# Attention of a decoder trunk: V units of two token tiles, rotation sums emitted one unit later, V units between K and Q, one block copy moved to ScalarE

## The diff under test

- A V unit covers two tiles of 128 tokens: 16 matmuls of 256 columns into the two halves of one bank, one copy of 512 columns by ScalarE. There are 8 such units per pair, not 16.
- The rotation's difference and sum are a step of their own ("sum"), emitted after the unit that follows the second half; the products have 8 buffers in place of 4. For pair 0 the sum proper is done by GpSimd.
- For pairs 1 and 2 the V units stand between those of K and Q; for pair 3 they stay at the end. In the K/V stage 6 V units (12 tiles) come first, the other two stand among K and Q.
- Of the block copy ScalarE takes bank 4 in addition to bank 5; VectorE keeps bank 3.
- The normalisation of a block is one step later at its root, "diff" is split in two steps that are emitted together, and the budgets of the filler differ by pair and place in a block.

```diff
-            if self.now[2] == KD:
+            if self.now[2] == (2 * KD if unit[0] == "V" else KD):
                 yield "done", unit, bank
...
+class Sums:
+
+
+    def __init__(self):
+        self.due = None
+
+    def after(self, steps):
+        for st in steps:
+            yield st
+            if st[0] == "done" and self.due:
+                yield self.due
+                self.due = None
+            if st[0] == "done" and st[1][0] in "KQ" and st[1][3] == 1:
+                self.due = ("sum",) + st[1][:3]
+
+
...
+
+
+SUMS = Sums()
+
+
 def kv_order():
 
     yield ("rope",)
     for kind in ("V", "K", "Q"):
         yield "w", kind, 0
-    f = Filler(proj_units(0, [("V", range(11))])[:-1], [0, 1, 2, 3])
+    f = Filler(proj_units(0, [("V", range(6))])[:-1], [0, 1, 2, 3])
     side = late_norm(4, 3) + n2(4, 3)
     for st in laid(f.flush(), side[:6] + [("lambda",)] + side[6:], ("done",), 2):
         yield st
     units = []
     for tb in range(NTB):
-        units += [("K", 0, tb, 0), ("K", 0, tb, 1)] + ([("V", 0, 11 + tb // 2)] if tb % 2 else [])
+        units += [("K", 0, tb, 0), ("K", 0, tb, 1)] + ([("V", 0, 6)] if tb == 2 else [])
     units.append(("end", "K", 0))
     for tb in range(NTB):
-        units += [("Q", 0, tb, 0), ("Q", 0, tb, 1)] + ([("V", 0, 13 + tb)] if tb < 3 else [])
+        units += [("Q", 0, tb, 0), ("Q", 0, tb, 1)] + ([("V", 0, 7)] if tb == 1 else [])
     units += [("end", "V", 0), ("end", "Q", 0)]
     f = Filler(units, [0, 1, 2, 3])
-    for st in f.flush():
+    for st in SUMS.after(f.flush()):
         yield st
+
+
+V_AFTER = {"K": (0, 1, 1, 2), "Q": (1, 1, 1, 1)}
+
+
+def next_units(p):
+
+    out = []
+    t = 0
+    for kind in "KQ":
+        for tb in range(NTB):
+            out += [(kind, p, tb, 0), (kind, p, tb, 1)]
+            for _ in range(V_AFTER[kind][tb]):
+                out.append(("V", p, t))
+                t += 1
+        out.append(("end", kind, p))
+    out.append(("end", "V", p))
+    return out
+
+
+OFFS = {'diff': 1, 'diff2': 1, 'sumsq': 2, 'root': 6, 'scale': 6, 'turn': 7}
+FILL = [(8.3, 1.95, 3.2), (7.5, 1.7, 1.5), (8.55, 1.2, 3.2), (4.0, 1.5, 1.5)]
...
-                f.units += proj_units(p + 1, [("K", range(NTB)), ("Q", range(NTB)), ("V", range(16))])
+                f.units += next_units(p + 1) if p + 1 < 3 else proj_units(3, [("K", range(NTB)), ("Q", range(NTB)), ("V", range(8))])
             else:
                 for tb in range(NTB):
                     yield "reload", tb
         if i + 1 < n:
             if ASTEPS[i + 1][0] != p:
-                for st in f.flush():
+                for st in SUMS.after(f.flush()):
                     yield st
             yield "s", i + 1
-        for st in f.emit((9.0 if kt == 0 else 1.7) if p < 3 else (4.0 if kt == 0 else 1.5)):
+        for st in SUMS.after(f.emit(FILL[p][0 if kt == 0 else 2 if kt == 4 * qb + 3 else 1])):
...
-                     (i + 6, ("scale", (h, qb))), (i + 7, ("turn", (h, qb)))]
+            todo += [(i + d, (name, (h, qb))) for name, d in OFFS.items()]
     rest = [st for due, st in todo]
...
                             fill(bank, v_sb if kind == "V" else turned, unit)
                     if kind == "V":
-                        t = unit[2]
-                        ins = matmul(PS(bank, 0, 256), XC[:, kc, t * 128:(t + 1) * 128], WP["V"][:, kc, :], kc == 0, kc == KD - 1)
+                        two, kv = divmod(kc, KD)
+                        t = 2 * unit[2] + two
+                        ins = matmul(PS(bank, 256 * two, 256 * two + 256), XC[:, kv, t * 128:(t + 1) * 128], WP["V"][:, kv, :],
+                                     kc == 0, kc == 2 * KD - 1, True)
                     elif kind == "O":
                         _, tb, mo = unit
...
                         q.wait_ge(ones_set, p % 2)
                         fill(3, o_lo, b)
-                        fill(4, o_lo, b)
+                        fill(4, o_hi, b)
...
-                        act(VVB[p % 2][:, t, :, 0:128], PS(bank, 0, 256).rearrange("p (a b) -> p a b", a=2), AF.Copy).then_inc(*v_sb.up(unit))
+                        act(VVB[p % 2][:, 2 * t:2 * t + 2, :, 0:128].rearrange("p t a b -> p (t a) b"),
+                            PS(bank).rearrange("p (a b) -> p a b", a=4), AF.Copy).then_inc(*v_sb.up(unit))
...
                             q.wait_ge(spilled[tb], 0)
+                    act(OSB[:, 3:6, :].rearrange("p a b -> p (a b)"), PS(4, 0, 387), AF.Copy)
                     act(OSB[:, 6:8, :].rearrange("p a b -> p (a b)"), PS(5, 0, 258), AF.Copy).then_inc(*o_hi.up(b))
...
                         cosr, sinr = ROPE[:, 0, ts(tb)], ROPE[:, 1, ts(tb)]
-                        ta, tc = TT4[tt % 4], TT4[(tt + 1) % 4]
+                        ta, tc = TT8[tt % 8], TT8[(tt + 1) % 8]
                         tt += 2
                         q.wait_ge(rope_in, 0)
                         q.wait_ge(proj_ps, unit)
-                        if held.get("rot"):
-                            q.wait_ge(rot, held["rot"])
                         if half == 0:
                             if unit == ("K", 0, 0, 0):
                                 q.wait_ge(mixed, (2, NFF - 1, NTB - 1))
                                 q.wait_ge(normed, (4, NTB - 1, "mix_norm1", KD - 1))
+                            old = order_of[(kind, p, tb)] - 2
+                            if old >= 0:
+                                q.wait_ge(rot, KQ[old])
+                                if KQ[old][1] == 0:
+                                    q.wait_ge(rot_hi, KQ[old])
                             tensor_tensor(ta, PS(bank), cosr, ALU.mult)
                             tensor_tensor(tc, PS(bank), sinr, ALU.mult).then_inc(*turned.up(unit))
-                            held["half"] = (ta, tc)
                         else:
                             tensor_tensor(ta, PS(bank), sinr, ALU.mult)
                             tensor_tensor(tc, PS(bank), cosr, ALU.mult).then_inc(*turned.up(unit))
-                            ac, as_ = held["half"]
-                            x = xx % 2
-                            xx += 1
-                            q.wait_ge(turned, unit)
-                            if xst_free[x]:
-                                q.wait_ge(rot_in[x], xst_free[x])
-                            tensor_tensor(XST[2 * x], ac, ta, ALU.subtract)
-                            tensor_tensor(XST[2 * x + 1], tc, as_, ALU.add).then_inc(*rot.up((kind, p, tb)))
-                            xst_free[x] = (kind, p, tb)
-                            held["rot"] = (kind, p, tb)
+                elif what == "sum":
+                    key = st[1:]
+                    n = order_of[key]
+                    a_cos, a_sin, b_sin, b_cos = TT8[4 * (n % 2):4 * (n % 2) + 4]
+                    q.wait_ge(turned, key + (1,))
+                    if n >= 2:
+                        q.wait_ge(rot_in[n % 2], KQ[n - 2])
+                    ins = tensor_tensor(XST[2 * (n % 2)], a_cos, b_sin, ALU.subtract)
+                    if key[1]:
+                        ins = tensor_tensor(XST[2 * (n % 2) + 1], b_cos, a_sin, ALU.add)
+                    ins.then_inc(*rot.up(key))
                 elif what == "copy":
                     b = st[1]
...
                             q.wait_ge(spilled[tb], 0)
-                    for g, (lo, hi) in enumerate(((0, 3), (3, 6))):
-                        ins = q.go(e.tensor_copy(OSB[:, lo:hi, :].rearrange("p a b -> p (a b)"), PS(3 + g, 0, 387)))
-                    ins.then_inc(*o_lo.up(b))
+                    q.go(e.tensor_copy(OSB[:, 0:3, :].rearrange("p a b -> p (a b)"), PS(3, 0, 387))).then_inc(*o_lo.up(b))
                 elif what == "diff":
                     b = st[1]
...
                     for t in range(4):
                         ins = tensor_scalar(OP[:, t, :], OSB[:, t, 0:128], dv("rcp", t), None, ALU.mult)
                     ins.then_inc(*epi.up(("n", b)))
+                elif what == "diff2":
+                    b = st[1]
+                    OP = OPS[BLOCKS.index(b) % 2]
                     q.wait_ge(epi, ("n", b))
                     for t in range(4):
...
+                elif what == "sum" and st[2] == 0:
+                    key = st[1:]
+                    n = order_of[key]
+                    q.wait_ge(turned, key + (1,))
+                    if n >= 2:
+                        q.wait_ge(rot_in[n % 2], KQ[n - 2])
+                    b_cos, a_sin = TT8[4 * (n % 2) + 3], TT8[4 * (n % 2) + 1]
+                    q.go(e.tensor_tensor(XST[2 * (n % 2) + 1], b_cos, a_sin, ALU.add)).then_inc(*rot_hi.up(key))
                 elif what == "wo":
                     q.wait_ge(rot, ("K", 3, NTB - 1))
...
-                    xx += 1
+                elif what == "sum":
+                    kind, p, tb = st[1:]
+                    x = order_of[(kind, p, tb)] % 2
                     dst = (KTB if kind == "K" else QTB)[p % 2]
                     q.wait_ge(rot, (kind, p, tb))
```

(37 more changed lines are left out.)

## The program it belongs to

```python
def shared_kv(h, kv_norm, w_kv, cos, sin):
    kv = (rmsnorm(h, kv_norm) @ w_kv).reshape(bsz, seq_len, N_HEADS, 2 * QK_DIM + V_DIM)
    k1 = apply_rope(kv[..., :QK_DIM], cos, sin)
    k2 = apply_rope(kv[..., QK_DIM:2 * QK_DIM], cos, sin)
    v = kv[..., 2 * QK_DIM:]
...
def apply_rope(t, cos, sin):
    t1, t2 = jnp.split(tf, 2, axis=-1)
    out = jnp.concatenate([t1 * c - t2 * s, t2 * c + t1 * s], axis=-1)
...
def diff_attn_layer(...):                     # N_HEADS = 8, QK_DIM = 64, V_DIM = 128
    q = (u @ w_q)...                          # rotated as k is
    # causal; two maps per head
    o = (softmax(q1 @ k1.T * scale) - lam * softmax(q2 @ k2.T * scale)) @ v
    o = rmsnorm(o, subln_g) * (1.0 - lambda_init)
    return o.reshape(bsz, seq_len, N_HEADS * V_DIM) @ w_o
```

## The kernel as it stood

| | before |
|---|---|
| time, median of 3 runs (lowest to highest) | 2785.94 us (2784.69 to 2829.51) |
| the profiled execution: its time, span of its slowest core | 2785.12 us, 2782.9 us |
| spans of the 8 cores | 2776.7 to 2782.9 us |
| busy over the span: TensorE, VectorE, ScalarE, GpSimd | 2616.2, 1357.7, 992.6, 321.8 us |
| chain of waits that ended last: TensorE, ScalarE, VectorE, issue | 79%, 8%, 7%, 3% |
| mean granted clock of the cores | 0.980 to 0.983 |

### Its profile

One profiled execution on the slowest core, in us unless ns is written; L12 is line 12 of the kernel. 1 busy time (PEld: TensorE's weight loads), 2 busy tenths in 40 slices (PEclk: granted clock), 3 DMA queues, 4 the chain that ended last, 5 costly groups with the idle time before them and its releaser, 6 DMA issues.

```text
span 2782.9 us, 34125 instructions; the slowest of 8 cores (2776.7 to 2782.9 us)
## 1 busy us (share of the span) xinstructions
PE 2616.2 (94%) x13624; PEld 1242.0 (45%) x13868; DVE 1357.7 (49%) x2308; ACT 992.6 (36%) x1844; POOL 321.8 (12%) x653
## 2 busy tenths in 40 slices
PE   7999999778799999999999999888888999999997
PEld 2444444333344444444444444455545544444443
DVE  2423434677744324457343256666565544343356
ACT  4111014688941110152101124367767762101124
POOL 0000000154400000000000000122222200000000
PEclk9999999989999999999999999999999999999999
DMA  7331252100213321404122215211113502223203
GB/s 169 50 57 16 38 83 39 31 1 1 31 16 58 49 40 26 64 1 61 27 42 46 38 39 145 66 35 32 23 28 71 139 1 36 37 35 53 31 15 121
DMA packets 63069, 131.49 MB, mean 47 GB/s; under 512 B 7616, under 2 KB 19264, under 8 KB 62784
## 3 DMA queue, kind: packets, MB, share of 16 engines
q0 software_dynamic: 32272, 84.95, 19.7%
q1 hardware_dynamic: 30640, 44.37, 5.0%
HBM read 189.05 MB, written 16.78 MB: 74 GB/s over the span
## 4 chain that ended last, share of the span: by engine, by line
PE 79%; ACT 8%; DVE 7%; issue 3%; SPq 1%; DMA 1%; POOL 1%; another core or an unknown queue 0%; DVEq 0%; ACTq 0%; POOLq 0%
PE ps L804 79%; ACT R L967 6%; DVE R L1138 3%; DVE R L1141 2%; ACT L967 2%; SPq L1514 1%; DVE R L1134 1%; DMA R<-xT 0%; DVE R L1317 0%; POOL R L1468 0%; DVE EC L1345 0%; DMA R<-R 0%; ACT ps L967 0%; DVE EC L1134 0%
## 5 line engine op out<-in xcount | busy, mean ns | idle before, releaser
L804 PE MATMUL ps<-R 128*128 128x512 bf16 (+4 forms) x13234 | 2558.9, 351 | 129.1 <-DVE R L1138 47.6
L804 PEld LDWEIGHTS ps<-R 128*128 128x128 bf16 (+1 forms) x13472 | 1207.6, 98 | 1455.3 <-issue 116.0
L967 ACT ACTIVATE R<-ps 128x512 bf16<-128x512 f32 (+6 forms) x1117 | 557.0, 542 | 1621.4 <-PE ps L804 1550.7
L1141 DVE TENSOR_TENSOR R<-R,ps 128x512 bf16<-128x512 f32 x352 | 241.7, 687 | 913.6 <-ACT R L967 912.7
L1138 DVE SCALAR_TENSOR_TENSOR R<-ps,R 128x512 f32<-128x512 f32 (+1 forms) x680 | 460.7, 684 | 180.2 <-PE ps L804 163.8
L967 ACT ACTIVATE R<-R 128x512 bf16<-128x512 f32 (+2 forms) x357 | 203.3, 612 | 109.6 <-DVE R L1138 87.5
L1138 DVE SCALAR_TENSOR_TENSOR R<-R,EC 128x512 bf16<-128x512 f32 (+3 forms) x392 | 219.1, 618 | 33.9 <-ACT R L967 32.8
L1378 POOL DMA_DIRECT2D R<-ffn_w_in x88 | 47.1, 537 | 1371.6 <-PE ps L804 1333.1
L1141 DVE TENSOR_TENSOR R<-ps,R 128x512 f32<-128x512 f32 x160 | 103.6, 684 | 93.9 <-PE ps L804 82.9
L1468 POOL TENSOR_TENSOR R<-R,EC 128x128 bf16<-128x128 bf16 x256 | 105.5, 429 | 375.6 <-ACT R L967 372.4
L1138 DVE SCALAR_TENSOR_TENSOR R<-ps,EC,R 128x511 f32<-128x511 f32 (+3 forms) x128 | 94.1, 746 | 52.4 <-PE ps L804 35.1
(11 more groups left out here) (34 smaller groups left out, 193.6 us busy)
## 6 DMA issues: line engine op xcount, KB each, us to landing
R<-ffn_w_in POOLq DMA_DIRECT2D x88, 512.0 KB, 6.3
R<-ffn_w_out POOLq DMA_DIRECT2D x88, 256.0 KB, 10.8
h_spill<-R SPq DMA_DIRECT2D x4, 2048.0 KB, 11.9
R<-R SPq DMA_DIRECT2D x256, 32.0 KB, 1.9
R<-h_spill SPq DMA_DIRECT2D x4, 2048.0 KB, 21.3
R<-xT SPq DMA_DIRECT2D x3, 2048.0 KB, 10.1
outT<-R SPq DMA_DIRECT2D x6, 1024.0 KB, 4.1
R<-rg_w_in POOLq DMA_DIRECT2D x2, 2048.0 KB, 26.7
```

The source lines that it names most:

```text
L804: return q.go(e.matmul(out, lhsT, rhs, start=first, stop=final, skip_group_check=shared))
L967: return q.go(e.activation(out, in_, func, bias=bias, scale=scale))
L1141: return q.go(e.tensor_tensor(out, in0, in1, op))
```

## Expected

TensorE was taken to set the time, busy 83 to 94%, losing time to waits for banks. Terms -12 - 6 - 3 + 4 - 4 = -21 us gave 2766 us, range 2748 to 2786.

## On the chip

The kernel needs nearly the same time, 0.39% less.

| | before | after |
|---|---|---|
| time (number of executions) | 2784.7 to 2785.9 us (3), median 2784.9 us | 2770.2 to 2776.6 us (5), median 2775.2 us |
| ratio | | 0.9961, 95% interval 0.9945 to 0.9977 |
| the profiled execution, span of its slowest core | 2782.9 us | 2773.4 us |
| spans of the 8 cores | 2776.7 to 2782.9 us | 2761.9 to 2773.4 us |
| busy over the span: TensorE, VectorE, ScalarE, GpSimd | 2616.2, 1357.7, 992.6, 321.8 us | 2631.1, 1333.7, 1001.1, 333.6 us |

The change makes the kernel faster by 0.4%, some 10 us.

The account below looks back on a forecast made before the run.

Parts of the forecast that it names:

- the handoff to the attention: Passage from K/V stage to attention: no term of its own; its waits counted in the rotation's 6.2 + 15.7 us.
- Later sums, and V spread between K and Q: K/V stage and attention: banks freed 1.3 us sooner and vector work spread, sparing 12 of 22 us of TensorE's waits.
- Moving one block copy to ScalarE: Block ends in attention: copying gains 0.2 us a block, the shorter VectorE queue more; 6 of 15 us spared.
- V copies of two tiles: V projection: about 126 copies of 386 ns become 64 of 600 ns; TensorE waits 3 us less for ScalarE.
- ScalarE's extra block copies: Long attention blocks: 31 copies of 0.5 us, 16 us, delay exponentials; V saves 10 us elsewhere; 4 us charged.
- Steadier work: K/V stage and attention: of 15 us lost to the granted clock, 4 us may come back.
- ScalarE at the block ends, and stores held back by later sums: Attention: 31 copies of 0.5 us land on the chain, later sums delay stores; +16 us, about 2795 us; no separate chance.

## Afterwards

### Why the prediction was wrong in size

**The main cause.** The kernel got faster by some 10 us because two gains outweigh two costs. The largest single gain is one that the prediction didn't name: the filler's new budgets, that is how many projection matmuls go between two attention steps. With the old budgets put back alone the kernel took 2782.7 us against 2775.2. The 31 blocks of queries after the first took 473.7 us against 465.0, and TensorE's waits in them came to 41.2 us against 32.6. The second gain is the reordering: with immediate sums, VectorE's copy of bank 4 and V units last put back together the kernel took 2784.5 us. The first cost is GpSimd's half of pair 0's rotation sums, which blocks the first causal masks (without it 2769.7 us). The second is that a V unit has two tiles (with single tiles 2768.9 us). Each part's worth is measured against the changed kernel, and they need not add. The differences of 5 to 6 us are smaller than the width of the ratios' intervals, and the kernel before itself moved by 3 us from one measurement to another; they rest on the single executions and on positions inside the profiles.

The forecast was a gain of about 20 us, to 2766 us; half of it came. The steps that failed are the handoff to the attention, which was put at nothing and cost 7.7 us, and the V units of two tiles, which were to save 3 us and cost about 6. Point by point:

- **Later sums, and V spread between K and Q, spare TensorE 12 of its 22 us of waits for the rotation's operations.** These waits fell from 21.9 to 13.3 us between 1680 and 2170 us, so by 8.6 and not 12, and for another reason than the step gave. With the sums emitted at once they did not rise (10.2 against 11.9 us, mean of the cores) and the kernel took 2775.2 us, as with them late. V between K and Q bought 2 to 4 us (2779.2 us without). The rest needs the budgets: with the old ones these waits were 23.4 us between 1790 and 2170 us, against 7.3.
- **Moving one block copy to ScalarE spares 6 of 15 us of the waits for VectorE's copy.** These waits fell from 15.0 to 4.2 us, which is more than forecast. But the move itself is only a part of that: with VectorE's copy put back alone they were 7.8 us, and the kernel took 2775.7 us. With the sums emitted at once they were 8.6 us as a mean of the cores, against 3.9, so it is here that the later sums act.
- **V copies of two tiles spare ScalarE 10 us, and TensorE 3 us of waiting for it. This step failed, sign included.** The row of 126 activations of 256 columns, from which it was reckoned, holds about as many exponentials of that width as V copies: there were 64 copies and are 32, and ScalarE's time for them fell from 24.8 to 19.2 us. Nor did TensorE gain by that: with single-tile units put back alone the kernel took 2768.9 us, 6 us less (10 less if each is compared with the kernel before measured beside it). TensorE's waits in the 31 blocks were 31.4 us with single tiles and 32.6 with pairs; the clock not granted was 9.4 us against 13.1. So the cost shows mostly as clock and only a little as waiting. What in the pairs brings it about stays open.
- **ScalarE's extra block copies delay exponentials: 4 us charged.** About this size: TensorE's waits for ScalarE rose from 7.5 to 12.1 us after 1790 us. But with the copy back on VectorE they were still 10.9 us, so only some 1 us of it is the copy; with single-tile V units they were 8.8.
- **Steadier work gives back 4 us of clock. In sum this failed.** The clock not granted (each interval at the half level, 1.2 of 2.4 GHz, counted by half its length, mean of the cores) came to 17.6 us before and 17.5 us after, from the first score matmul to the end of the last block of queries. In the 31 blocks after the first it fell by 3.1 us, from 16.2 to 13.1, much as forecast. In the handoff, up to the end of the first block, it rose by as much: it was 1.4 us before and 4.5 us after, where TensorE stood longest, and 0.1 us with the sums on VectorE. The Trainium skill, "TensorE: Matmul & The Clock Gate", section "What's actually happening", says that the throttled state is the default and activity releases it; the handoff's rows agree.
- **The handoff from K/V to attention was left out, and that omission cost most.** The forecast took the waits there as part of the rotation's 22 us to be reduced. In fact the first block of queries ended 7.7 us later (1783.0 against 1775.3 us) and TensorE stood 5.6 us for a causal mask. The diff gives GpSimd a sum that waits for a store, in the queue that also holds the masks. The prediction named ScalarE at the block ends, and stores held back by later sums, as the danger. The danger lay in a third queue, that of the least busy engine (12% of the span).

The 31 blocks after the first gained 17.1 us; the 7.7 us lost before them make up most of what is missing from the forecast 20. That these blocks came near the forecast is in part luck, since the budgets, which the sum didn't name, bring half of it. With GpSimd's sums on VectorE the gain over the kernel before was 16.9 us.

### What to carry to other kernels

When a piece of work goes to an idle engine, ask what stands behind it in that engine's queue and what it waits for itself: a sum of 1.8 us on an engine busy 12% of the time cost 5.6 us, because it waited for a store ahead of a mask that everyone needed. Batching copies saves the copying engine's time (24.8 to 19.2 us here), which is worth nothing in itself; here the smaller unit won by 6 us. And in a diff that changes structure and constants together, price the constants too: here the old budgets cost the 31 blocks 8.7 us, and no single part of the reordering more than 5.3. Where waits and clock are added up apart, it also shows which of the two a part acts on: the budgets act on waits, the size of the V units mostly on the clock.

### What the runs showed of the hardware

GpSimd's sum of two 128x512 f32 operands to bf16 took 1.27 us in three of its eight instances on the slowest core and 1.76 to 1.78 us in the other five. VectorE makes the other half of the same tile:

```profile
1737.94 1.27 POOL L1503 TENSOR_TENSOR R<-R 128x512 bf16<-128x512 f32 x1 [1.83 <-DVE R L1186]
1738.98 0.78 DVE L1186 TENSOR_TENSOR R<-R 128x512 bf16<-128x512 f32 x1
...
1743.87 0.69 DVE L1186 TENSOR_TENSOR R<-R 128x512 bf16<-128x512 f32 x1 [2.91 <-DMA R<-R]
1743.92 1.78 POOL L1503 TENSOR_TENSOR R<-R 128x512 bf16<-128x512 f32 x1 [4.70 <-DMA R<-R]
```

At 1743.9 us the same store's landing released both; VectorE began 0.05 us ahead and ran its 0.69 us, and GpSimd took 0.5 us more than its 1.27. At 1737.9 us VectorE was still in a product out of a bank, which did not slow GpSimd; VectorE's half began 1.04 us later and took 0.78 us. On another core (core 0) it began 0.52 us after GpSimd's:

```profile
1754.05 1.27 POOL L1503 TENSOR_TENSOR R<-R 128x512 bf16<-128x512 f32 x1 [0.73 <-DMA R<-R]
1754.57 1.30 DVE L1186 TENSOR_TENSOR R<-R 128x512 bf16<-128x512 f32 x1
```

There VectorE's half took 1.30 us. In all 64 pairs on the 8 cores the engine that began first kept its time (0.69 or 1.27 us), and from the first start to the last end it was 1.81 to 1.83 us, whichever began and however far apart. So on operands in SBUF the two halves do not overlap: the second one waits for the first. The Trainium skill, "GPSIMD Engine Reference", section "Key points", lists contention of GpSimd with VectorE instructions that have two inputs in SBUF, as this sum has; these rows agree. VectorE alone made both halves in 1.29 us (the row at 1776.62 us with its sums put back). Splitting the sum thus spared VectorE 0.6 us a tile at best, and made the pair of halves 0.5 us longer.
